# Projecting in 512-column groups, keys first, with the banded attention between the last chunks' products

**Profiler page.** How to read it: one execution, slowest core, us unless ns; L and a number is a source line. 1 busy time by engine, 2 the same in 40 slices (tenths; PEclk the granted TensorE clock), 3 DMA queues, 4 the chain that set the end, 5 groups by cost and what they waited for, 6 DMA issues and landing times.

```text
span 474.3 us, 6574 instructions; the slowest of 8 cores (466.4 to 474.3 us)
## 1 busy us (share of the span) xinstructions
PE 427.2 (90%) x2370; PEld 366.0 (77%) x2370; DVE 340.8 (72%) x508; ACT 263.7 (56%) x408; POOL 127.6 (27%) x93
## 2 busy tenths in 40 slices
PE   1668769999988789999999998999999999999995
PEld 0658669999867667777888888888888888888873
DVE  2498986779888768898654877777867766666644
ACT  4342436867537857778778355544465544445522
POOL 5077620222304628696775000000000000000000
PEclk9959879999959988999999999999999999999999
DMA  7574435896550000400001943564557555656302
GB/s 228 188 249 155 134 108 206 275 289 235 121 192 1 2 0 1 178 0 1 1 2 54 340 138 114 193 202 160 178 183 229 209 178 184 190 191 205 120 0 88
DMA packets 21613, 67.83 MB, mean 143 GB/s; under 512 B 4644, under 2 KB 6309, under 8 KB 20558
## 3 DMA queue, kind: packets, MB, share of 16 engines
q1 hardware_dynamic: 21488, 67.35, 43.0%
q10 hardware_dynamic: 94, 0.07, 0.2%
HBM read 66.33 MB, written 1.06 MB: 142 GB/s over the span
## 4 chain that ended last, share of the span: by engine, by line
PE 69%; DVE 11%; DMA 8%; ACT 4%; issue 3%; DVEq 3%; POOL 1%; SPq 1%; POOLq 0%; ACTq 0%
PE ps L1414 12%; PE ps L113 9%; PE ps L115 9%; PE ps L114 9%; PE ps L1415 6%; DMA sb_raw<-in_x_chunks 4%; PE ps L995 3%; PE ps L996 3%; PE ps L1060 3%; PE ps L1070 3%; DMA sb_raw<-in_w_in 2%; PE ps L978 2%; DVE sb_ring L196 2%; PE ps L554 1%; DVEq L484 1%
## 5 line engine op out<-in xcount | busy, mean ns | idle before, releaser
L196 DVE TENSOR_TENSOR sb_ring<-sb_raw,sb_ring 128x1024 fp32r<-128x1024 f32 x92 | 108.7, 1221 | 23.1 <-ACT sb_ring L183 22.7
L183 ACT ACTIVATE sb_ring<-sb_raw 128x1024 fp32r<-128x1024 f32 x96 | 96.8, 1048 | 15.2 <-POOL sb_raw L136 6.0
L1414 PE MATMUL ps<-sb_kt,sb_ring 128*128 128x512 f32 (+1 forms) x280 | 94.1, 386 | 0.0
L113 PE MATMUL ps<-sb_ring 128*128 128x256 f32 x224 | 68.0, 304 | 11.9 <-DVE sb_ring L200 8.1
L1415 PE MATMUL ps<-sb_kt,sb_ring 128*128 128x256 f32 (+1 forms) x280 | 75.7, 271 | 0.0
L114 PE MATMUL ps<-sb_ring 128*128 128x256 f32 x224 | 66.0, 295 | 0.0
L115 PE MATMUL ps<-sb_ring 128*128 128x256 f32 x224 | 65.9, 294 | 0.0
L1414 PEld LDWEIGHTS ps<-sb_kt,sb_ring 128*128 128x128 f32 x280 | 52.6, 188 | 10.6
L113 PEld LDWEIGHTS ps<-sb_ring 128*128 128x128 f32 x224 | 46.0, 205 | 14.3 <-DVE sb_ring L200 8.6
L1415 PEld LDWEIGHTS ps<-sb_kt,sb_ring 128*128 128x128 f32 x280 | 52.9, 189 | 1.1
L113 PE MATMUL ps<-sb_ring,sb_act_t 128*128 128x512 f32 x128 | 50.4, 394 | 2.9 <-DVE sb_act_f L1342 1.8
(11 more groups left out here) (168 smaller groups left out, 819.1 us busy)
## 6 DMA issues: line engine op xcount, KB each, us to landing
sb_raw<-in_w_up SPq DMA_DIRECT2D x32, 512.0 KB, 3.8
sb_raw<-in_w_down SPq DMA_DIRECT2D x32, 512.0 KB, 4.5
sb_raw<-in_x_chunks SPq DMA_DIRECT2D x16, 512.0 KB, 6.9
sb_arena<-in_x_rows SPq DMA_DIRECT2D x8, 1024.0 KB, 7.1
sb_raw<-in_w_in SPq DMA_DIRECT2D x12, 512.0 KB, 5.0
sb_raw<-in_w_o SPq DMA_DIRECT2D x8, 512.0 KB, 9.4
sb_arena<-bias_row SPq DMA_DIRECT2D x1, 1536.0 KB, 9.5
sb_x_own<-in_x_own SPq DMA_DIRECT2D x1, 1024.0 KB, 4.9
```

What stands on the lines that cost most here:

```text
L113: nc.tensor.matmul(out, stat_hi, mov_hi, start=first, stop=False)
L183: nc.scalar.activation(ring[:, slot_of(i), 0], raw[:, i % RAW], ACT.Copy).then_inc(hi_made, 1)
L196: nc.vector.tensor_tensor(ring[:, slot_of(i), 1], raw[:, i % RAW], ring[:, slot_of(i), 0].bitcast(F32), ALU.subtract).then_inc(lo_made, 1)
L1414: nc.tensor.matmul(product(m)[:, :, tokens], ring[:, slot, 0, w], h_t[:, :, kk, tokens], start=kk == 0, stop=False)
```

**Old kernel.**

| | us |
|---|---|
| time, median of 3 runs (lowest to highest) | 477.55 (475.95 to 491.79) |
| the profiled execution: its time, and its span on the slowest core | 476.49, 474.3 |
| PE busy in the span | 427.2 (90%) |
| DVE busy in the span | 340.8 (72%) |
| ACT busy in the span | 263.7 (56%) |
| POOL busy in the span | 127.6 (27%) |

**Computes.**

```python
def rmsnorm(x, g):
    xf = x.astype(jnp.float32)
    y = xf * lax.rsqrt(jnp.mean(xf * xf, axis=-1, keepdims=True) + EPS)
    return (y * g.astype(jnp.float32)).astype(x.dtype)
...
    h = rmsnorm(x, g_pre_mix[l])
    proj = h @ w_in[l]
    qa, ka, va, qb, kb, vb = jnp.split(proj, split_idx, axis=-1)
...
    out_a = global_axial_gqa(qa, ka, va, q_norm_a[l], k_norm_a[l])
    out_b = window_sink_gqa(qb, kb, vb, sink_b[l], rel_bias)
    mix = jnp.concatenate([out_a, out_b], axis=-1) @ w_o[l]
    x = x + rmsnorm(mix, g_post_mix[l])
    h = rmsnorm(x, g_pre_ffn[l])
    u = jax.nn.relu(h @ w_ffn_up[l])
    f = (u * u) @ w_ffn_down[l]
    x = x + rmsnorm(f, g_post_ffn[l])
```

**Patch.** The columns of w_in are laid out in three groups of 512: the keys and values of A and of B; the queries of A; the queries of B. The own chunk and the chunk around it meet the first group, then come the two query groups, whose eight quarter pieces lie in the key buffer; the other six chunks follow as units of 256 columns. POOL no longer scales pieces of w_in; ACT and DVE apply the gain to all twelve as they split them. The columns of each A head are permuted on the host so that the rotation swaps halves, and a reversed view of a head gives the swapped product. Products with cos and sin are made straight from PSUM, their sum is scaled by the head norm only as it is written doubled; for the chunks, DVE does both the sum and the scaling. The rescaling by row norms of B keys moves from DVE to ACT, and row statistics and gain tables to POOL. Three of the four blocks of banded attention are laid between the products of the last six chunks, in 24 numbered slots of a quarter unit; the fourth follows the last slot. First maxima are taken over 1,024 columns at a time, four of eight within the slots. The splitting of the first four pieces of w_o moves from beside the banded attention into the global sweep (high on ACT, low on POOL). The bias is fetched for four heads at a time. The core of the diff:

```diff
-W_LOADS = [W_KVA, W_QA0, W_QA1, W_QB0, W_QB1, W_KVB]
...
-P_PIECES = 2 * LOADS
+W_KT = PIECE // NB
+QUARTERS = KT // W_KT
...
+def in_pieces():
+    order = [("g", 0), ("x", 0, 0), ("g", 1), ("g", 2), ("x", 0, 1), ("g", 3), ("x", 1, 0), ("x", 1, 1)]
+    order += [(name, q) for name in ("qa", "qb") for q in range(QUARTERS)]
+    return order + [("x", c, half) for c in range(2, CHUNKS) for half in range(2)]
...
+POSTS += [("ka", WIDE + c - 2, c) for c in range(2, CHUNKS)]
+Q_POSTS = 4
+QA_POST, QB_POST, CHUNK_POST = 4, 4 + Q_POSTS, 4 + 2 * Q_POSTS
+BLOCKS = [(b, g) for g in range(NG) for b in range(OT)]
+SLOT_COUNT = QUARTERS * (CHUNKS - 2)
+BLOCK_AT = [4, 11, 18, 24]
+FIRST_AT = [14, 16, 20, 22]
 
...
+    def gain_parts(i):
+
+        for j in range(W_KT):
+            at = W_KT * PIECES[i][1] + j
+            yield j, slice(j * NB, (j + 1) * NB), g_pre[:, at:at + 1]
...
+    def add_and_scale(eng, on, p):
+
+        eng.wait_ge(products_added, norm_number(p) - (0 if p < CHUNK_POST else Q_POSTS))
+        on.tensor_tensor(plain, plain, swapped, ALU.add)
+        eng.wait_ge(head_rstd_made, norm_number(p))
+        at_least(eng, turned, p - 1)
+        eng.drain()
+        value = plain.rearrange("p (i c) -> p i c", c=HD).unsqueeze(2)
+        factor = head_rstd[:].unsqueeze(2).unsqueeze(3)
+        to = rot[:, p % 2].rearrange("p (i e c) -> p i e c", e=2, c=HD)
+        on.tensor_tensor(to, spread(value, [P, OT * NG, 2, HD]), spread(factor, [P, OT * NG, 2, HD]), ALU.mult).then_inc(rot_made, 1)
...
+    def turned_products(dve, p):
+
+        n = POSTS[p][1]
+        dve.wait_ge(v_hi_made, n + 1 if n < U_QA else n - 1)
+        dve.wait_ge(own_tables_made if n == U_OWN else tables_made, 1)
+        at = rows(n)
+        for t in range(OT):
+            value = heads(p)[:, t].rearrange("p (h j c) -> p h j c", j=2, c=HD // 2)[:, :, ::-1]
+            factor = sin[:, at.start + t].rearrange("p (j c) -> p j c", j=2).unsqueeze(1)
+            to = swapped.rearrange("p (t h j c) -> p t h j c", t=OT, h=NG, j=2)[:, t]
+            nc.vector.tensor_tensor(to, value, spread(factor, [P, NG, 2, HD // 2]), ALU.mult)
+        nc.vector.tensor_reduce(head_ss[:].unsqueeze(2), plain.rearrange("p (i c) -> p i c", c=HD), AX, ALU.add)
+        dve.drain()
+        nc.vector.scalar_tensor_tensor(out=head_var[:].rearrange("p (t h) -> p t h", t=OT), in0=head_ss[:].rearrange("p (t h) -> p t h", t=OT),
+                                       scalar=1.0 / HD, in1=spread(eps_var[:, at].unsqueeze(2), [P, OT, NG]), op0=ALU.mult, op1=ALU.add).then_inc(head_var_made, 1)
+        nc.vector.tensor_tensor(plain.rearrange("p (t h c) -> p t h c", t=OT, c=HD), by_head(heads(p)), spread(cos[:, at].unsqueeze(2), [P, OT, NG, HD]),
+                                ALU.mult).then_inc(products_added, 1)
...
+    def query_products(dve):
+
+        dve.wait_ge(head_squared, norm_number(QA_POST))
+        dve.wait_ge(q_tables_made, 1)
+        value = product(U_QA).rearrange("p t (h j c) -> p t h j c", j=2, c=HD // 2)
+        to = q_swapped.rearrange("p t (h j c) -> p t h j c", j=2, c=HD // 2)
+        for t in range(OT):
+            factor = sin[:, t].rearrange("p (j c) -> p j c", j=2).unsqueeze(1)
+            nc.vector.tensor_tensor(to[:, t], value[:, t, :, ::-1], spread(factor, [P, NG * GRP, 2, HD // 2]), ALU.mult)
+        for t in range(OT):
+            nc.vector.tensor_reduce(q_ss[:, t].unsqueeze(2), q_plain[:, t].rearrange("p (h c) -> p h c", c=HD), AX, ALU.add)
+        dve.drain()
+        nc.vector.scalar_tensor_tensor(out=q_var[:], in0=q_ss[:], scalar=1.0 / HD, in1=spread(eps_var[:, 0:OT].unsqueeze(2), [P, OT, NG * GRP]),
+                                       op0=ALU.mult, op1=ALU.add).then_inc(head_var_made, 1)
+        nc.vector.tensor_tensor(by_head(q_plain), by_head(product(U_QA)), spread(cos[:, 0:OT].unsqueeze(2), [P, OT, NG * GRP, HD]),
+                                ALU.mult).then_inc(unit_taken, 1)
+        dve.drain()
+        nc.vector.tensor_tensor(q_plain, q_plain, q_swapped, ALU.add)
+        dve.drain()
...
+    def quarter(pe, n, q):
...
+        for kk, t in inner:
+            cols = slice(kk % 4 * OWN + t * P, kk % 4 * OWN + (t + 1) * P)
+            x_hi, x_lo = (ring[:, x_slots(x) + kk // 4, e, cols] for e in range(2))
+            name = "qa" if n == U_QA else "qb" if n == U_QB else "g"
+            w_hi, w_lo = (part[:, kk % W_KT] for part in parts_of_piece(PIECES.index((name, kk // W_KT))))
+            if n >= WIDE:
+                w_hi, w_lo = w_hi[:, 0:OWN], w_lo[:, 0:OWN]
+            done = three_passes(nc, product(n)[:, t], x_hi, x_lo, w_hi, w_lo, kk == 0, kk == KT - 1)
+        if q == QUARTERS - 1:
...
+    def on_tensor(pe, meanwhile):
+        for q in range(QUARTERS):
+            quarter(pe, U_OWN, q)
+        for q in range(QUARTERS):
+            quarter(pe, U_AROUND, q)
+            if q == 0:
+                meanwhile(pe)
+            if q == 1:
+                turn(pe, 0)
+            if q == 3:
+                turn(pe, 1)
+        for q in range(QUARTERS):
+            quarter(pe, U_QA, q)
+            if q == 1:
+                turn(pe, 2)
+            if q == 3:
+                turn(pe, 3)
+        for q in range(QUARTERS):
+            quarter(pe, U_QB, q)
+            if q >= 2:
+                turn(pe, q + 2)
...
+    def on_tensor(pe):
+        for z in range(END):
+            u, q = divmod(z, QUARTERS)
+            proj["quarter"](pe, WIDE + u, q)
+            if z == 0:
+                for p in range(QA_POST + 2, QB_POST):
+                    proj["turn"](pe, p)
+                pe.wait_ge(k["fold_made"], 1)
+            if z == 1:
+                for p in range(QB_POST, QB_POST + 2):
+                    proj["turn"](pe, p)
+            if z in (2, 3):
+                proj["turn"](pe, QB_POST + z)
+            if q == 2 and u > 0:
+                proj["turn"](pe, CHUNK_POST + u - 1)
+            for n, at in enumerate(BLOCK_AT):
+                if z in (at, at + 1):
+                    for h in range(2 * (z - at), 2 * (z - at) + 2):
+                        window["scores"](pe, n, h)
+                for j in range(3):
+                    if z == at + 3 + j:
+                        window["turn_probs"](pe, n, j)
+                if z == at + 5:
+                    window["weigh"](pe, n, 0)
+                if z == at + 6:
+                    for j in range(1, 3):
+                        window["weigh"](pe, n, j)
+                if z == at + 8:
+                    window["fold_o"](pe, n)
+            for i, at in enumerate(FIRST_AT):
+                if z == at:
+                    world["multiply_first"](pe, i)
+        last = OT * NG - 1
+        for h in range(2):
+            window["scores"](pe, last, h)
+        for j in range(1, 3):
+            window["weigh"](pe, last - 1, j)
         for h in range(2, GRP):
-            tensor_scores(pe, 0, h)
-        scores_and_maxima(1, range(2))
-        for n in range(TOTAL):
-            last = n == TOTAL - 1
-            if last:
-                more_maxima(pe, 0)
-            else:
-                scores_and_maxima(n + 1, range(2, 3))
-            turn_probs(n)
-            if last:
-                weigh(n - 1, 1)
-            else:
-                scores_and_maxima(n + 1, range(3, GRP))
-            if n > 0:
-                turn_o(n - 1)
-            if last:
-                first_scores(pe, 0)
-
-                pe.wait_ge(pt_lo_made, TOTAL)
-                more_maxima(pe, 1)
-            weigh(n, 0)
-            if n + 2 < TOTAL:
-                scores_and_maxima(n + 2, range(2))
-            if n != TOTAL - 2:
-                weigh(n, 1)
-        first_scores(pe, 1)
-        turn_o(TOTAL - 1)
-
-    return {"scores": tensor_scores, "gpsimd": on_gpsimd, "scalar": on_scalar, "vector": on_vector, "tensor": on_tensor}
...
+        window["fold_o"](pe, last - 1)
+        proj["turn"](pe, CHUNK_POST + CHUNKS - 3)
+        for i in range(FIRSTS, FIRSTS + 2):
+            world["multiply_first"](pe, i)
+        for j in range(2):
+            window["turn_probs"](pe, last, j)
+        for i in range(FIRSTS + 2, 2 * FIRSTS):
+            world["multiply_first"](pe, i)
+        window["turn_probs"](pe, last, 2)
+        for j in range(3):
+            window["weigh"](pe, last, j)
+        for m in range(2):
+            world["max_products"](pe, 1, m)
```

More of the change, by code:

```diff
@@ L118, in pieces, with is_weight, q_number, parts @@
 def pieces(nc, a, k):
[L120 to L142, removed]
+    raw, ring, kt = k["raw"], k["ring"], k["kt"]
+    loaded, hi_made, lo_made, g_pre = k["loaded"], k["hi_made"], k["lo_made"], k["g_pre"]
+    q_used, unit_done = k["q_used"], k["unit_done"]
+    def is_weight(i):
+        return i < P_PIECES and PIECES[i][0] != "x"
+    def q_number(i):
+        return PIECES[i][1] + (QUARTERS if PIECES[i][0] == "qb" else 0)
+    def parts(i):
+        if i >= P_PIECES:
```

(161 more changed lines are left out.)

1120 lines of the change are left out of this document (551 added, 569 removed).

**Estimate beforehand.** It took no engine as full before the global sweep, with PE waiting on DVE's work. From 477.5 us it took 25 for an earlier sweep and added back 2: about 455 us, 441 to 471 in 8 cases of 10.

**Effect.** The edit cost 5.1% of the run time.

The change makes the kernel slower: 501.61 us (median of 4 runs, 500.46 to 503.93) against 478.44 us (median of 4 runs, 475.95 to 491.79), a ratio of 1.051 with a 95% interval of 1.044 to 1.058. The profiled execution took 500.46 us, and its slowest core, core 1, spans 498.7 us.

The account below looks back on a forecast made before the run.

Parts of the forecast that it names:

- PE's gaps up to 70 us: Before the global sweep: PE idles 28 us up to 70 us, needing split pieces and rotated queries, both from DVE.
- The 11.8 us that PE waited before transposes: Counted within PE's 28 us idle up to 70 us: PE waits 11.8 us before transposes alone.
- DVE would need some 112 us: Before the global sweep: DVE, busy 130.9 us, saves 8 us in query rotation and about 11 more, needing some 112.
- three of four banded blocks fill gaps between products: Banded attention before the global sweep: three of its four blocks were to fill gaps between products; no separate size given.
- With DVE busy three quarters of the time, as now, the global sweep starts near 150 us: Start of the global sweep: DVE's busy share stays, so the sweep starts near 150 us and not near 175.
- the 25 us forecast: Gain before the global sweep, which was to start near 150 us and not near 175: 25 us less.
- I give back 2 us: Global sweep: it takes over splitting four w_o pieces while PE is already full, 64.8 of 65 us; costs 2 us.
- The way to the other side: The 24 slots tie four engines together; 1.5 us unabsorbed waiting each loses 36 us, about 489 us; slower: chance 0.06.

**Why the prediction was wrong.**

The prediction said 455 us and the kernel took 501.6, against 478.4 before. It had the amount of DVE's work right, and it laid the banded attention where there was no room for it.

Three stretches are told apart here. The first part ends with the last product of the query groups. "The stage" follows it, the products of the last six chunks of x, cut into 24 slots; three of the four banded blocks now lie between them. "The tail" is the banded work from there to the first score of the global sweep. Figures are of core 1 unless they are called medians, which are of the eight cores.

- **The first part.** It said that PE's gaps up to 70 us would shrink, as the queries leave the head of the path. They did: the last product of the query groups comes at 73.6 us in place of 88.6. By medians the gain is 10 us (86 to 76). A part of it is only moved, as the last transposes of queries now come in the stage. The 11.8 us that PE waited before transposes, which the prediction counted up to 70 us, are those of the first 175 us; 9.7 of them lay before 70 us.
- **DVE's work.** It said DVE would need some 112 us before the global sweep. Measured: 42.4 + 52.3 + 16.9 = 111.6 us. The rotation of the queries did lose its slow operations. After the change:

```profile
L549 DVE TENSOR_TENSOR sb_arena<-sb_arena,sb_q_rstd 128x512 f32<-128x512 f32 x4 | 2.7, 685 | 0.1
L530 DVE TENSOR_TENSOR sb_arena<-ps,sb_arena 128x512 f32<-128x512 f32 x2 | 1.3, 682 | 0.0
...
L539 DVE TENSOR_TENSOR sb_arena<-sb_arena 128x1024 f32<-128x1024 f32 x1 | 1.2, 1224 | 0.1
```

  The swapped products of all queries take 1.3 us in place of 6.7. Their sum and the doubled write, now apart, take 3.9 in place of 4.2. An operation on 512 columns takes 682 ns, where one on 256 had taken 1717 ns while POOL was scaling weights. It also reads the product from PSUM now and no longer from SBUF. Which of the two made the difference was not isolated.
- **The step that failed: "three of four banded blocks fill gaps between products".** There were no such gaps. PE's idle time lay in the first 70 us; in the 60 us after them, where the six chunks run and where the change puts the blocks, PE was busy for 58.1 us, by the very table of busy times that the prediction used. It took the idle time of one stretch and spent it in another. Cut at the stage itself, PE was busy for 37.75 of 39.0 us. With the banded work in it, PE is busy for 64.8 us of 84.2 and idle for 19.4, most of it in hand-offs to ACT and DVE within a block, which stop the products behind them as well.
- **The main cause of the measured outcome** is that the stage had no room for the banded work, and that this work in its new form needs more time than before. The stage grew from 39.0 to 84.2 us, and the tail, relieved of three blocks, shrank by 11.8 us only, from 39.1 to 27.3. Shown by experiment: with loads of x ahead and keys turned late, moving the blocks out from between the products took the stage from 80 to 46 us and the tail from 29 to 63 (medians), and the total stayed (504.04 us, and 504.5 in a single run). Either way the two take 109 us, where they took 78 in the trace of the kernel before, which by all signs is of another chip; the changed kernel, traced in the same set as the kernel before, also takes 109. With keys turned early and a stall for rows left in the stage, the same move cost 7.3 us (507.81 to 515.08), so the blocks do use idle time where there is some.
- **A cost that the prediction did not see: the banded work in its new form.** Alone behind the products it takes 63 us, where the old form took 38 with nearly as many matmuls (medians, 177 against 169 matmuls on core 3). Putting the work elsewhere first had to earn back these 24 us. On core 3 about half of them, 11.7 us, is PE busy for longer, at a granted clock of 0.80 in place of 0.96, and the other half, 12.2 us, is PE idle. Blocks follow each other every 12.3 us and not every 7, with each block's exponentials in the chain that ended last. The length is measured. That the single set of probabilities causes it is read from the chains and from the code; the written order, in which a block's scores come behind the last weighing of the one before, is a rival that no run separates from it. Beginning the blocks 5 slots apart and not 7 did not shorten the tail (65 us).
- **The second part of the cause: a load behind a wait.** Pieces of x were issued behind rows of x that waited for squares, so ACT stood for them, 10.6 us in this stage. With the pieces ahead from the fourth chunk on, the kernel took 499.1 us beside 505.3 for the change itself on one chip: 6.2 us of the 15.6 us lost there.
- **"With DVE busy three quarters of the time, as now, the global sweep starts near 150 us".** DVE was busy for 111.6 of 185.1 us, 60%. A share of busy time was carried over from one order of work to another with other waits. The start of the sweep before was misread too: it was 166.7 us and not 175, so 8 of the 25 us forecast were not there to be won.
- **"I give back 2 us" in the sweep** held: 85.3 to 87.2 us. Another 4.1 us were lost behind it. Of these 1.7 us are one new wait of PE for POOL, at the last sums of the sweep, in which POOL now also splits four pieces of w_o; 2.3 us are longer busy time of PE.
- **The way to the other side** that the prediction named, 1.5 us of waiting for each of 24 slots and 489 us in all, was right in kind. The stage grew by 45.2 us, 1.9 us a slot, but only 18.2 us of that are idle time of PE, 0.8 us a slot; the other 27.0 are longer busy time of PE, as the banded matmuls that were to fit into gaps found none, and part of it was at a lower granted clock. Its sum of 489 us also leaves out the 2 us given back in the sweep.

Two steps stay open: how much of the 24 us of the new banded form comes from the single set of probabilities and how much from the written order, and how the total would change at the old clock in the tail.

**What to carry to other kernels.**

Before work is moved into gaps, read the busy share of the engine that it needs in the very stretch that will receive it; idle time elsewhere on the same engine is no room. When work is cut up to be spread over slots, measure the cut-up form alone first: here it took 24 us more than the old one, with fewer buffers and another order. A load that nothing needs to wait for shouldn't stand in a queue behind one that waits for a buffer: ask of every load what is written ahead of it.

**What the runs showed of the hardware.**

The granted clock made part of the loss. In the changed kernel PE is busy for only 2.33 of the last 5 us before the sweep, and the sweep then begins at half clock, the lower level of 1.2 GHz (core 1):

```profile
180.00:185.00 5.00, 2.33 (x6) 1.12 (x6) 2.31 (x4) 0.60 (x1) 0.00 (x0) 0.75 0.08 4
185.00:190.00 5.00, 4.90 (x15) 4.13 (x16) 0.89 (x1) 2.79 (x4) 0.00 (x0) 0.50 0.00 0
190.00:195.00 5.00, 3.17 (x8) 1.63 (x8) 2.99 (x4) 1.01 (x2) 2.35 (x1) 0.50 0.00 0
```

Over the whole sweep the granted clock was 0.92 after and 0.96 before. With all the banded work behind the products, the clock in the tail was 0.80 against 0.96 on core 3, and 177 matmuls kept PE busy for 40.8 us where 169 had taken 29.1. There PE was busy for 0.71 of the 4 us from 156 to 160 us, and the clock was 0.50 from 160 to 172 us. The Trainium skill, TensorE: Matmul & The Clock Gate, Part 1, says that the throttled state is the default and activity releases it, and gives 426.7 ns from start to start for 512 columns in that state. The trace agrees, with 512-column scores every 0.43 us from 185.7 to 188.3 us, at a granted clock of 0.50.

The same two kernels differed by 24 us in one set of runs (477.6 and 501.6) and by 16 us in another (489.7 and 505.3). In the first set the cores of the kernel before had a mean granted clock of 0.96 to 0.98 in the profiled execution; in the other most of them had 0.90 to 0.91. Ratios of edits from different sets do not compare to within a per cent; the first reading of what the order of loads is worth, 3% from ratios of 1.051 and 1.021, became 1.4% on one chip (1.033 and 1.019).
